# First layer's attention: dilated steps grouped ahead of local steps in the last four query blocks

## The diff under test

In the first layer's list, the steps behind the first twelve are sorted by block, then mixer, then pair. Each of blocks 1 to 4 so has its four "a" steps (pairs 0 to 3) and then its four "b" steps, where it had a, b, a, b, ... The second layer keeps its order. The number of steps of a block, and all places counted in steps, stay.

```diff
         self.steps = [(ti, i, p, m) for ti, i in enumerate(ORDER[l]) for p in range(NP) for m in ("baf" if l == 0 and ti == 0 else "ab")]
+        if l == 0:
+
+            self.steps[3 * NP:] = sorted(self.steps[3 * NP:], key=lambda z: (z[0], z[3], z[2]))
         self.count = len(self.steps)
```

## The computation

```python
h = rms_norm(x, g_attn); proj = h @ w_in          # q, k, v of both mixers
oa = dilated attention: three banded attentions (window, dilation) = (128,1), (512,4), (2048,16),
     joined by the softmax of their log-denominators      # 8 heads
ob = local attention, window 128, with a sink per head    # 8 query heads, 2 key heads
x += concat(rms_norm(oa), rms_norm(ob)) @ w_out
x += (silu(h2 @ w_gate) * (h2 @ w_up)) @ w_down           # h2 = rms_norm(x)
```

## The kernel as it stood

| what | value |
| --- | --- |
| time, median of 3 | 1315.47 us (1313.71 to 1316.34) |
| profiled execution: its own time | 1313.01 us |
| profiled execution: span of the slowest core (5) | 1311.2 us |
| TensorE matmul busy | 1246.1 us, 95% |
| VectorE busy | 571.7 us, 44% |
| ScalarE busy | 429.5 us, 33% |
| GpSimd busy | 420.8 us, 32% |

### One profiled run, no edit

The page is one execution under the profiler, slowest core; times in us unless marked ns, Lnnn a source line. Parts: engine busy times, 40 slices in busy tenths (PEclk is TensorE's granted clock), DMA queues, the critical chain, the costliest instruction groups (busy, mean ns, idle before and its releaser), DMA issues.

```text
span 1311.2 us, 21705 instructions; the slowest of 8 cores (1301.9 to 1311.2 us)
## 1 busy us (share of the span) xinstructions
PE 1246.1 (95%) x8649; PEld 1187.0 (91%) x8649; DVE 571.7 (44%) x1396; ACT 429.5 (33%) x931; POOL 420.8 (32%) x515
## 2 busy tenths in 40 slices
PE   5999999899898999999999999999999989799999
PEld 3999999887788989999999999999889857699999
DVE  3555457554883541323123312232775645522222
ACT  5433234554674442222212221111543333410000
POOL 1322226754863673342224232420342133100000
PEclk8999999898999999999999999999999989899999
DMA  7122121611006436644555355210044260199920
GB/s 231 40 68 75 59 69 60 165 40 37 13 1 194 146 96 133 154 103 129 115 146 127 99 129 128 65 33 1 23 167 136 80 211 2 54 325 323 340 67 21
DMA packets 41940, 144.44 MB, mean 110 GB/s; under 512 B 4560, under 2 KB 12336, under 8 KB 40752
## 3 DMA queue, kind: packets, MB, share of 16 engines
q1 hardware_dynamic: 38512, 119.46, 29.3%
q10 hardware_dynamic: 3328, 23.59, 8.4%
HBM read 134.44 MB, written 25.35 MB: 122 GB/s over the span
## 4 chain that ended last, share of the span: by engine, by line
PE 80%; DVE 6%; ACT 4%; DMA 4%; POOL 3%; issue 2%; SPq 0%; POOLq 0%; DVEq 0%; ACTq 0%
PE ps L1778 52%; PE ps L1783 13%; PE ps L1960 3%; PE ps L2018 2%; PE ps L1859 2%; PE ps L1938 2%; DMA v_last_sb<-v_last 1%; POOL q_hi L978 1%; PE ps L1926 1%; DMA w_raw<-weights 1%; PE ps L1795 1%; PE ps L1927 1%; POOL q_lo L981 1%; PE ps L1989 1%; DMA x<-x 1%
## 5 line engine op out<-in xcount | busy, mean ns | idle before, releaser
L928 POOL TENSOR_TENSOR w_lo<-w_raw,w_hi 128x1024 fp32r<-128x1024 f32 x100 | 242.3, 2440 | 517.4 <-ACT w_hi L1070 517.3
L1778 PE MATMUL ps<-g_hi,w_hi 128*128 128x322 f32 x832 | 260.6, 313 | 2.6 <-DVE g_lo L1585 2.0
L1778 PE MATMUL ps<-g_lo,w_hi 128*128 128x322 f32 x832 | 259.3, 312 | 0.0
L1778 PE MATMUL ps<-g_hi,w_lo 128*128 128x322 f32 x832 | 259.2, 312 | 0.0
L1778 PE MATMUL ps<-h_hi,w_hi 128*128 128x322 f32 (+1 forms) x528 | 172.7, 327 | 0.0
L1070 ACT ACTIVATE w_hi<-w_raw 128x1024 fp32r<-128x1024 f32 x102 | 104.4, 1051 | 197.2 <-PE ps L1778 183.8
L1778 PE MATMUL ps<-h_lo,w_hi 128*128 128x322 f32 (+1 forms) x528 | 166.1, 315 | 0.0
L1778 PE MATMUL ps<-h_hi,w_lo 128*128 128x322 f32 (+1 forms) x528 | 165.9, 314 | 0.0
L1778 PEld LDWEIGHTS ps<-g_hi,w_hi 128*128 128x128 f32 x832 | 157.7, 190 | 3.4 <-issue 2.5
L1778 PEld LDWEIGHTS ps<-g_hi,w_lo 128*128 128x128 f32 x832 | 157.8, 190 | 0.3 <-issue 0.2
L1778 PEld LDWEIGHTS ps<-g_lo,w_hi 128*128 128x128 f32 x832 | 157.9, 190 | 0.0
(11 more groups left out here) (211 smaller groups left out, 2115.2 us busy)
## 6 DMA issues: line engine op xcount, KB each, us to landing
w_raw<-weights SPq DMA_DIRECT2D x120, 512.0 KB, 4.5
shifted_a<-cache_a ACTq DMA_DIRECT2D x8, 2044.0 KB, 15.5
w_whole_hi<-weights SPq DMA_DIRECT2D x28, 512.0 KB, 17.6
w_whole_lo<-weights SPq DMA_DIRECT2D x28, 512.0 KB, 18.2
x<-x SPq DMA_DIRECT2D x4, 1288.0 KB, 11.5
k_s_sb<-k_s SPq DMA_DIRECT2D x2, 1792.0 KB, 10.6
v_out<-stage ACTq DMA_DIRECT2D x10, 322.0 KB, 2.9
k_out<-k_stage ACTq DMA_DIRECT2D x10, 322.0 KB, 2.2
```

The lines of the kernel that those rows point to most:

```text
L928: nc.gpsimd.tensor_tensor(w_lo[slot][:], raws[raw_of(l, n)], w_hi[slot][:].bitcast(F32), ALU.subtract).then_inc(w_split[0], 1)
L1778: mm = pe.matmul(out, a[slot][:, at * P:(at + 1) * P], right[b], start=(first and i == 0), stop=(last and i == 2))
```

## On the chip

Change in run time: +1.1%.

| what | before | after |
| --- | --- | --- |
| time, median | 1314.59 us (4 runs) | 1327.32 us (4 runs, 1323.66 to 1337.74) |
| ratio | 1 | 1.0107, 95% interval 1.0081 to 1.0133 |
| profiled execution: span of the slowest core | 1311.2 us | 1326.9 us |
| spans of the eight cores | 1301.9 to 1311.2 us | 1308.6 to 1326.9 us |
| first layer's attention, mean of eight cores | 156.6 us | 166.5 us |

Attention is counted here from the start of the first to the start of the last value mix of the first layer on each core. The kernel became 1.07% slower, about 14 us by the ratio; 9.9 us of it lie in the first layer's attention.

The account below looks back on a forecast made before the run. TensorE was taken to lead the first layer's attention until about 316 us, then share the lead with VectorE and GpSimd. 1315.5 + 4.0 (early step) + 1.5 (balance) = 1321.0 us, range 1316.5 to 1325.5 us.

Parts of the forecast that it names:

- the early step: Block 1's dilated step of pair 3, now step 15 instead of 18, needs o_far before its reload lands; 4.0 us lost.
- the join: Where tile 0 meets tile 1: o_far of pair 3 lands at about 299.6 us, so VectorE stands still about 4.6 us.
- No later slack gives this back: Behind VectorE's wait lie the sample's sums, turning and 9.58 us mix on TensorE, so the wait costs 4.0 us.
- The balance term: Block 4, block 3 a little: four heavy dilated steps together load VectorE more than alternating ones; 1.5 us lost.
- The way out to no loss: Step 15's mask comes later, reload nearly landed, and light end steps shorten the drain about 1 us; time 1315.5 us.

## Looking back

### Why the prediction was wrong

The sum forecast 5.5 us of loss: 4.0 us for the early step at the join of block 0 and block 1, 1.5 us for the balance of the engines. The time came out 12.7 us later by the medians (14 us by the ratio, 11.3 us without the longest of the four runs), above the range in each case.

The main cause of the outcome: the dilated step of pair 3 in block 1 stands three places earlier and needs far results (the mix over the far keys) that are still on their round trip through DRAM; TensorE first waits 4.1 to 5.1 us behind VectorE for them and then runs at 0.50 to 0.69 of its full clock in the next stretch. Moving that single step in the old order made the attention 8.5 us longer and the kernel 0.70% slower; the whole change with only that step back in its old place was 0.18% slower.

Point by point:

- That the join is the danger, and which step and which data do it: right. The reload was placed at about 299.6 us and the mask ran at 300.48 us; the wait on VectorE was put at 4.6 us and was 4.7 us.
- "No later slack gives this back: I count 4.0 us": this is the step that failed, by its size. It priced the early step by the wait alone and put the slower matmuls behind the wait at nothing, without a reason. In the attention the join cost about 8.3 us, and the 4.0 us were only its first half. By attention's length as the mean of eight cores: before 156.6 us; grouped with pair 3's step late 157.9 us; the whole change with TensorE kept at work in the wait (40 and 44 transposes of an identity matrix whose result nobody reads) 162.4 and 162.0 us; the whole change 166.5 and 165.9 us. So the order costs 1.3 us, the wait itself 4.3 us (162.2 less 157.9), and what idleness does to TensorE's clock 4.0 us (166.2 less 162.2). The split is not sharp: summed over the stretches of 240 to 420 us, what the granted clock lacks to 1.00 comes to an estimate of 6.5 us with pair 3's step late, 8.9 us with 40 transposes and 13.9 us with the change, so that the 4.3 us may hold some clock too.
- What the sum left out: TensorE's granted clock. TensorE had been at full clock and then stood idle for 4.1 to 5.1 us; after it the granted clock was 0.50 to 0.69 in the next ten microseconds on all eight cores, that is, largely the lower of its two levels, 1.2 GHz, where it had been 1.00. The sample's mix, 144 small matmuls, took 10.99 us and not 9.58 us on the slowest core, and the mixes and turns ahead of it 1.78 and 1.09 us, not 1.08 and 0.67 us. With the wait filled by the 40 transposes the clock stayed at 1.00 and the mix at 9.58 us on seven cores, though VectorE waited as before (4.4 us on core 5). The Trainium skill, "TensorE: Matmul & The Clock Gate", section "HAM oscillation — how this bites in real kernels", tells of this: a wait for data lets the clock be throttled again, and the work behind the wait starts cold. The traces here agree, with 0.52 behind a wait of 4.3 us on core 5. A long wait is not needed for every fall: the kernel before had 0.67 to 0.83 in 310 to 320 us, right behind the sample's mix, with TensorE 9.6 to 9.8 us busy.
- The balance term, 1.5 us: right in size. With everything grouped but pair 3's step of block 1 the attention was 1.3 us longer, with blocks 2 to 4 grouped 1.4 us. In time this was 0.15% to 0.18%. That VectorE is what limits there was only argued, and no run tests it, so the size may be luck.
- The way out to no loss, a mask later than placed: it did not happen. VectorE came to the mask of the early step at about 295.8 us on the slowest core, near the 295 us of the forecast.

Left open: attention holds 9.9 us of the loss in the profiled executions, against 11.3 to 14 us in the time. The profiled cores came out further apart (18.3 us between fastest and slowest, 9.3 us before), but two other runs of the change show 12.5 and 14.2 us. From the end of the first layer's attention to the second layer's they took 2.0 us longer; two kernels without the early step show 1.6 and 1.4 us of this as well, and the one with nothing but the early step took 0.6 us less than before, so that nothing here makes it the early step's doing. It was not taken apart further.

Open too is how much of the 4.0 us of clock reaches the whole time. With 40 transposes in the wait the kernel took 1323.64 us, where the change alone, at another time, took 1325.91 us (the median without its longest run); with 44, beside the change, it took 1323.4 us against a single 1324.12 us.

### What to carry to other kernels

A list of steps also carries distances: before steps are sorted, look for the ones that read what another step sends through DRAM, and keep as many steps between them as the trip lasts. Here three places made a difference of about 8.3 us in the attention.

A wait that stops TensorE has two prices, its length and the work behind it at a lower clock; here they were about equal in the attention, 4.3 and 4.0 us, though how much of the second reaches the whole time is not settled. Price the second from the clock column in other stretches of the same profile, and test it by giving TensorE harmless work in the wait.

### What the runs showed of the hardware

One wait of 4.1 to 5.1 us was enough to bring the granted clock from 1.00 to 0.50 to 0.69 over the next ten microseconds, eight cores of eight. Transposes of an identity matrix that nobody reads kept it up: with 44 of them in the wait the clock stayed at 1.00 on all eight cores, and with 40 on seven. The eighth still waited 0.9 us and had 0.66; that the 0.9 us did it is not shown. The clock also falls without a long wait: in the kernel before it was 0.67 to 0.83 on all eight cores in 310 to 320 us, behind the 144 and 32 small matmuls of the sample's mix, with TensorE 9.6 to 9.8 us busy. The lower clock hides in the busy time: eight matmuls of the value mix show 1.78 us busy behind the wait and 1.08 us at full clock.
